# Issue the expert down-projection weights from SyncE, interleaved with the up-projection weights, instead of from GpSimd

## The chip, the cores and the metric

One NeuronCore of one Trainium2 chip runs the whole program in one launch. The metric is device time in microseconds (us). The matrix engine is TensorE (PE in the profile), the vector engine DVE, the activation engine ACT, GpSimd POOL and SyncE SP. The profile gives what the clock of TensorE was granted as a share of 2.4 GHz: 1.00, or 0.50 for 1.2 GHz.

## What is computed

Two layers of a trunk over 256 tokens of width 1024, in float32. Each layer is a mixer (mLSTM and gated MLP), then a channel mixer: a dense SwiGLU in layer 0, a top-2-of-8 mixture of experts in layer 1. The change touches the last only:

```python
def swiglu(t, w1, w3, w2):
    return (jax.nn.silu(t @ w1.astype(t.dtype)) * (t @ w3.astype(t.dtype))) @ w2.astype(t.dtype)

def moe_ffn(h, w_router, w1, w3, w2):
    ...
    for e in range(N_EXPERTS):
        out = out + combine[:, e:e + 1].astype(t.dtype) * swiglu(t, w1[e], w3[e], w2[e])
    return out.reshape(B, S, D)
```

One expert has w1 and w3 of 1024 x 3584 and w2 of 3584 x 1024, all float32. All eight experts are read, 352 MB.

## The kernel before

**Tiling.** The up weights (w1, w3) of an expert come in N13 = 28 *up items* of 1024 KB, 128 partitions x 4 rows x 512 columns; the down weights (w2) in N2 = 28 *down blocks* of 512 KB, 128 x 1024. An item goes DRAM -> ring buffer in SBUF -> two rounded fp32r parts -> TensorE. ACT makes the high part by a copy (`high13` line 571 for an up item, `high2` line 578 for a down block), DVE the low part by a subtraction (`low13` line 821, `low2` line 827), and TensorE multiplies high x high, low x high and high x low: 12 matmuls of 512 columns for an up item (line 1543), 6 for a down block (line 1564). The tokens of an expert are gathered into 128 slots by one-hot matmuls (line 1504) and scattered back (line 1518).

**Rings.** There are R13 = 4 buffers for up items and R2 = 4 for down blocks. A load into a ring buffer waits until DVE has made the low part of the item four earlier, which counts the semaphores `w13_lo` or `w2_lo`. The high parts have HI = 4 buffers each, the low parts LO = 2, and these are given free by TensorE.

**Order of the work.** There is no scheduler: each engine has its own program, written out by hand, and runs it in order. Within an expert TensorE takes up item c and then down block c-5 (LAG = 5); at the seam between experts, up items 0 to 4 of the next go with down blocks 23 to 27 of the last. For the first expert up items 0 to 4 are taken alone. ACT and DVE prepare the same sequence one or two items ahead. At the head of the first expert, ahead of its loop, ACT does these in this order (lines 749 to 755):

```python
            nc.scalar.activation(spare[:], ident[0:1, 0:1], ACT.Silu)
            for m in range(2):
                high2(0, W2_MOE + m)
            high13(0, W13_MOE + 4)
            silu(0, 0)
            high13(0, W13_MOE + 5)
            high13(0, W13_MOE + 6)
```

**Queues.** SP issues all up items (line 427) and GpSimd all down blocks (line 526), so the two streams are issued independently of each other. GpSimd issues down blocks 0 to 3 of the first expert before its share of the mixer of layer 1 (the loop `for i in range(R2)`, line 529), as soon as the last blocks of the dense mixer have left the ring, and goes on with block 4 after the router's norm (line 539). Up item and down block numbers in this document count from 0 within the first expert, unless another is named.

Of the kernel before, what the change touches and what calls it, by code (L numbers as in the profile page):

```python
# [28 lines left out]
P = 128  # L29
# [7 lines left out]
DFF, DFE, E = 2752, 3584, 8  # L37
# [6 lines left out]
NJ = E * (SEQ // PASS)  # L44
KH = KD // 2
R13, R2 = 4, 4
HI, LO = 4, 2
MIX = 6
W13_MOE = 2 * (2 * MIX + ND)
W2_MOE = 2 * ND  # L50
N13 = 28
N2 = DFE // P
NB = DFE // 512
LAG = 5
# [20 lines left out]
def trunk(nc, x, mix_norm_g, w_in, conv_w, conv_b, w_q, w_k, w_v, w_if, b_if, skip_m,  # L75
# [4 lines left out]
    with ctx:  # L80
# [3 lines left out]
        def sem(name):  # L84
            return ctx.enter_context(nc.semaphore(name))
# [3 lines left out]
        w13_wide = [w[:].rearrange("p k w f -> p k (w f)") for w in w13]  # L89
        w2 = [sb(f"w2_{i}", [P, D]) for i in range(R2)]  # L90
# [105 lines left out]
        last_ij = sb("last_ij", [1, 1], i32)  # L196
# [13 lines left out]
        s_wsp = sem("wsp_loaded")  # L210
        w13_rdy = [sem(f"w13_loaded_{i}") for i in range(R13)]
        w2_rdy = [sem(f"w2_loaded_{i}") for i in range(R2)]
        s_const = sem("constants_made")
        s_prm_ps = sem("params_transposed")
        s_prmT = sem("params_in_sbuf")
# [80 lines left out]
        route_r = sem("routing_ready")  # L296
# [7 lines left out]
        w13_lo = sem("w13_low_ready")  # L304
        s13_used = sem("w13_parts_used")
        w2_hi = sem("w2_high_ready")
        w2_lo = sem("w2_low_ready")
# [41 lines left out]
        def _(sp):  # L349
# [27 lines left out]
            for name, ap in (("mix_norm_g", mix_norm_g), ("ffn_norm_g", ffn_norm_g),  # L377
                             ("conv_b", conv_b), ("skip_m", skip_m),
                             ("mh_norm_g", mh_norm_g), ("gm_out_g", gm_out_g)):
                r, n = ROWS[name]  # L380
                sp.dma_start(prm[r:r + n, :], ap.rearrange("l (k p) -> (l k) p", p=P)).then_inc(s_prm, 16)
            r, n = ROWS["conv_w"]
            sp.dma_start(prm[r:r + n, :], conv_w.rearrange("l j (k p) -> (l j k) p", p=P)).then_inc(s_prm, 16)
            r, n = ROWS["b_sp"]
# [22 lines left out]
            for u in range(ND):  # L407
                wd = dense_width(u)
                for a in range(2):
                    n = ring_slot(2 * w13_item(0, MIX + u) + a)  # L410
# [6 lines left out]
                load_w_in(1, i)  # L417
            load_w_out(1)

            def load_expert(j, e):  # L420

                for c in range(N13):
                    b, w, a = c // 4, (moe_w1, moe_w3)[c % 4 // 2], c % 2
                    n = (W13_MOE + c) % R13

                    sp.wait_ge(w13_lo, j * N13 + (W13_MOE + c - R13 + 1))
                    sp.dma_start(w13_wide[n],
                                 w[0, bass.ds(e, 1), a * KH * P:(a + 1) * KH * P, b * 512:(b + 1) * 512]
                                 .rearrange("e (k p) f -> p (e k) f", p=P)).then_inc(w13_rdy[n], 32)

            load_expert(0, 0)
            with sp.Fori(1, E) as e:
                load_expert(e, e)
            sp.wait_ge(lg_ps, 1)
            sp.dma_start(fgb, final_norm_g.rearrange("(a d) -> a d", a=1).to_broadcast((P, D))
                         ).then_inc(s_fgb, 16)
# [1 line left out]
            last_step = sp.value_load(last_ij[0:1, 0:1], min_val=E - 1, max_val=NJ - 1)  # L438
            with sp.If(last_step >= E):
                with sp.Fori(0, E) as e:  # L440
                    load_expert(e + E, e)
            with sp.Else():
                sp.nop()
            for t in range(NT):
# [5 lines left out]
        @block.gpsimd  # L450
        def _(pool):
            links = [0]

            def link(ins):

                links[0] += 1
                ins.then_inc(pool_chain, 1)
                pool.wait_ge(pool_chain, links[0])

            nc.gpsimd.memset(ident[:], 0.0)  # L460
            nc.gpsimd.memset(ones_pp[:], 1.0)
            nc.gpsimd.memset(neg_half[:], -0.5)
            link(nc.gpsimd.memset(sel[:], 0.0))
            nc.gpsimd.affine_select(out=ident[:], in_=ident[:], compare_op=ALU.not_equal, fill=1.0,
                                    base=0, pattern=[[-1, P]], channel_multiplier=1)
            nc.gpsimd.affine_select(out=before[:], in_=ones_pp[:], compare_op=ALU.is_gt, fill=0.0,
                                    base=0, pattern=[[1, P]], channel_multiplier=-1)
            nc.gpsimd.affine_select(out=sel[:], in_=sel[:], compare_op=ALU.not_equal, fill=1.0,
                                    base=0, pattern=[[-1, H], [0, P]], channel_multiplier=1)
            nc.gpsimd.iota(slot_no[:], pattern=[[1, PASS]], base=0,  # L470
                           channel_multiplier=0, allow_small_or_imprecise_dtypes=True)
            nc.gpsimd.iota(expert_no[:], pattern=[[0, NT], [1, E]], base=0,
                           channel_multiplier=0, allow_small_or_imprecise_dtypes=True
                           ).then_inc(s_const, 1)

            def rsqrt(n):

                pool.wait_ge(var_r, n + 1)
                nc.gpsimd.tensor_tensor(rstd[:], var[:], neg_half[:, 0:NT], ALU.pow).then_inc(rstd_r, 1)

            def mixer(l):
                rsqrt(2 * l)
                pool.wait_ge(gvar_r, l + 1)
                nc.gpsimd.tensor_tensor(grstd, gvar, neg_half[:, 0:NT], ALU.pow).then_inc(grstd_r, 1)
                pool.wait_ge(s_small, 64 + 32 * l)
                for t in range(NT):
                    pool.wait_ge(vn_r, NT * l + t + 1)
                    nc.gpsimd.tensor_tensor(v_gate[:, t, :], v_gate[:, t, :], gvb[:], ALU.mult
                                            ).then_inc(vg_r, 1)

                pool.wait_ge(qkv_ps, 8 * l + 4)
                for h in range(H):
                    ins = nc.gpsimd.tensor_scalar(xcT[:, h, :], xcT[:, h, :], col("skip_m", l * H + h),
                                                  None, ALU.mult)
                ins.then_inc(skip_r, 1)
                pool.wait_ge(yvar_r, l + 1)
                nc.gpsimd.tensor_tensor(yrstd, yvar, neg_half[:, 0:NT], ALU.pow).then_inc(yrstd_r, 1)

                pool.wait_ge(wexp_r, 2 * (l + 1))
                for b in range(2):  # L500
                    d = wS[:, :, 256 * b:256 * b + P]
                    nc.gpsimd.affine_select(out=d, in_=d, compare_op=ALU.is_ge, fill=0.0, base=0,
                                            pattern=[[0, H], [1, P]], channel_multiplier=-1
                                            ).then_inc(wmask_r, 1)
                pool.wait_ge(hvar_r, l + 1)
                nc.gpsimd.tensor_tensor(hrstd, hvar, neg_half[:, 0:NT * H], ALU.pow).then_inc(hrstd_r, 1)  # L506

            mixer(0)
            rsqrt(1)

            def w2_slot(m, j=0):


                if m >= R2:
                    pool.wait_ge(w2_lo, j * N2 + (m - R2 + 1))
                return m % R2

            for m in range(2 * ND):
                n = min(P, DFF - m * P)
                i = w2_slot(m)  # L520
                pool.dma_start(w2[i][0:n, :], dense_w2[0, m * P:m * P + n, :]).then_inc(w2_rdy[i], 16)

            def load_w2(j, e, i):

                n = w2_slot(W2_MOE + i, j)
                pool.dma_start(w2[n][:], moe_w2[0, bass.ds(e, 1), i * P:(i + 1) * P, :]  # L526
                               .rearrange("a p d -> p (a d)")).then_inc(w2_rdy[n], 16)

            for i in range(R2):
                load_w2(0, 0, i)  # L530
            mixer(1)

            pool.wait_ge(num_ps, L * H)
            pool.dma_start(gainb, ffn_norm_g[1:2, :].to_broadcast((P, D))).then_inc(s_gain, 16)
            rsqrt(3)
            pool.wait_ge(s_gain, 16)
            pool.wait_ge(xs_a, 1)
            nc.gpsimd.tensor_tensor(xs[:, 0, :], xs[:, 0, :], gainb, ALU.mult).then_inc(xs_p, 1)
            for i in range(R2, N2):
                load_w2(0, 0, i)  # L540
            with pool.Fori(1, E) as e:
                for i in range(N2):
                    load_w2(e, e, i)
            pool.wait_ge(route_r, 1)
            last_step = pool.value_load(last_ij[0:1, 0:1], min_val=E - 1, max_val=NJ - 1)
            with pool.If(last_step >= E):
                with pool.Fori(0, E) as e:
                    for i in range(N2):
                        load_w2(e + E, e, i)
            with pool.Else():  # L550
                pool.nop()
            pool.wait_ge(var_r, 5)
            nc.gpsimd.tensor_tensor(rstd[:], var[:], neg_half[:, 0:NT], ALU.pow).then_inc(rstd_r, 1)

# [2 lines left out]
        def _(act):  # L557
# [15 lines left out]
            def high2(j, m):  # L573


                act.wait_ge(w2_rdy[m % R2], j * (16 * N2 // R2) + 16 * (m // R2 + 1))
                act.wait_ge(s2_used, j * N2 + (m + 1))
                nc.scalar.activation(s2h[:, m % HI], w2[m % R2][:], ACT.Copy).then_inc(w2_hi, 1)  # L578

# [107 lines left out]
            for u in range(ND):  # L687

                n = 2 * w13_item(0, MIX + u)
# [5 lines left out]
                p = 2 * (u % 2)  # L695
# [37 lines left out]
            last_step = act.value_load(last_ij[0:1, 0:1], min_val=E - 1, max_val=NJ - 1)  # L733
# [892 lines left out]
```

## Time and profile before

| | |
|---|---|
| time, median of 3 runs | 1447.67 us (1446.79 to 1448.41) |
| the profiled execution: its own time | 1449.66 us |
| its span, first to last instruction | 1448.0 us |
| TensorE busy | 1402.8 us (97%) |
| DVE, ACT, POOL busy | 1130.5, 898.9, 169.0 us |
| mean granted TensorE clock | 0.979 |
| moved by DMA | 417.91 MB, 289 GB/s over the span |

Times in the rows count from the start of the span. The expert stage runs from about 440 us to 1430 us. The ends of matmuls are modelled: a matmul shows 0.39 us and the next starts 0.23 us after it, so the distance of the starts tells the pace. The time of a load from issue to landing is not shown for the 1024 KB items; their landing is seen where ACT waited for one. The names hT_h, arena and the like in a row are the program's names for storage that several stages share; every ring buffer is called w. The router and gathering at 430 to 445 us use the same engines.

### The profile page before, as it was taken

What the parts mean: (1) busy time and instruction counts of PE and PEld (TensorE: products, weight loads), DVE (VectorE), ACT (ScalarE), POOL (GpSimd) and SP (SyncE); (2) the same over time, 40 slices, a digit from 0 to 9 for tenths busy, and PEclk for the clock granted to TensorE, in tenths of its full rate; (3) what the DMA queues carried; (4) which work ended last, traced back from release to release, by engine and by line L of the source; (5) the groups of instructions that cost most, each with busy time, mean ns of one, the idle gap of its engine ahead of it and who ended that gap; (6) DMA issues with size and microseconds to landing.
All of it is one profiled execution on the core that took longest, in us unless ns stands there. A gap on an engine that the chain in (4) does not pass through costs nothing.

```text
span 1448.0 us, 20350 instructions
## 1 busy us (share of the span) xinstructions
PE 1402.8 (97%) x7117; PEld 1192.7 (82%) x7117; DVE 1130.5 (78%) x1078; ACT 898.9 (62%) x841; POOL 169.0 (12%) x288
## 2 busy tenths in 40 slices
PE   7998999989989999999999999999999999999995
PEld 6878999989867888888888888888888888888884
DVE  5666445546668988987988898898889889879885
ACT  5544344433637767667777667677677767667772
POOL 0211000002010111111111111111111111111110
PEclk9899999999999999999999999999999999999997
DMA  8236655634336998999999999899989989999992
GB/s 286 103 117 204 220 187 168 200 115 146 98 121 209 365 376 331 356 382 360 343 364 372 332 352 379 335 369 361 373 331 360 377 322 366 379 369 335 361 349 73
DMA packets 199299, 417.91 MB, mean 289 GB/s; under 512 B 13100, under 2 KB 39828, under 8 KB 199252
## 3 DMA queue, kind: packets, MB, share of 16 engines
q1 hardware_dynamic: 163748, 288.04, 56.4%
q0 software_dynamic: 35504, 129.25, 23.5%
q8 instruction: 29, 0.48, 0.1%
q14 instruction: 18, 0.15, 0.0%
HBM read 416.21 MB, written 1.05 MB: 288 GB/s over the span
## 4 chain that ended last, share of the span: by engine, by line
PE 91%; DVE 3%; issue 2%; SPq 1%; ACT 1%; POOL 1%; DMA 1%; POOLq 0%; DVEq 0%; ACTq 0%
PE pb L1543 42%; PE pb L1564 20%; PE pb L1243 20%; PE pb L1504 2%; PE pb L1551 2%; PE pb L1250 1%; PE pb L1518 1%; PE pb L1325 1%; PE pb L1307 1%; DVE s13l L821 1%; DMA w<-in_w_in 1%; POOL arena L506 1%; DVE arena L979 0%; DVE x_sb L1032 0%; DVE arena L999 0%
## 5 line engine op out<-in xcount | busy, mean ns | idle before, releaser
L821 DVE TENSOR_TENSOR s13l<-w,s13h 128x2048 fp32r<-128x2048 f32 x270 | 616.9, 2285 | 60.7 <-ACT s13h L571 29.9
L571 ACT ACTIVATE s13h<-w 128x2048 fp32r<-128x2048 f32 x270 | 516.0, 1913 | 42.4 <-DMA w<-in_moe_w 34.1
L1543 PE MATMUL pb<-s13h,hT_h 128*128 128x512 f32 x896 | 355.0, 396 | 0.1
L1543 PE MATMUL pb<-s13h,hT_l 128*128 128x512 f32 x896 | 349.4, 390 | 0.0
L1543 PE MATMUL pb<-s13l,hT_h 128*128 128x512 f32 x896 | 348.7, 389 | 0.0
L827 DVE TENSOR_TENSOR s2l<-w,s2h 128x1024 fp32r<-128x1024 f32 x246 | 299.8, 1219 | 5.6 <-ACT s2h L578 4.1
L578 ACT ACTIVATE s2h<-w 128x1024 fp32r<-128x1024 f32 x246 | 258.2, 1051 | 7.1 <-DMA w<-in_moe_w 7.0
L526 POOL DMA_DIRECT2D w<-in_moe_w x224 | 118.4, 529 | 898.8 <-DVE s2l L827 886.0
L1543 PEld LDWEIGHTS pb<-s13h,hT_l 128*128 128x128 f32 x896 | 168.2, 188 | 36.0
L1543 PEld LDWEIGHTS pb<-s13h,hT_h 128*128 128x128 f32 x896 | 168.3, 188 | 33.5 <-DVE s13l L821 0.7
L1543 PEld LDWEIGHTS pb<-s13l,hT_h 128*128 128x128 f32 x896 | 168.5, 188 | 33.2
L747 ACT ACTIVATE gT_h<-pb 128x512 fp32r<-128x512 f32 x56 | 33.5, 599 | 181.0 <-PE pb L1551 181.0
L1564 PE MATMUL pb<-s2h,gT_h 128*128 128x512 f32 x448 | 138.1, 389 | 1.5 <-DVE gT_l L1165 1.5
L1564 PE MATMUL pb<-s2h,gT_l 128*128 128x512 f32 x448 | 138.3, 390 | 0.0
L1564 PE MATMUL pb<-s2l,gT_h 128*128 128x512 f32 x448 | 137.9, 389 | 0.0
L1243 PE MATMUL pb<-hT_h,s13h 128*128 128x256 f32 (+1 forms) x416 | 117.8, 283 | 0.0
L1243 PE MATMUL pb<-hT_h,s13l 128*128 128x256 f32 (+1 forms) x416 | 117.6, 283 | 0.0
L1243 PE MATMUL pb<-hT_l,s13h 128*128 128x256 f32 (+1 forms) x416 | 117.6, 283 | 0.0
L1564 PEld LDWEIGHTS pb<-s2h,gT_h 128*128 128x128 f32 x448 | 83.9, 188 | 19.5 <-issue 1.7
L1564 PEld LDWEIGHTS pb<-s2h,gT_l 128*128 128x128 f32 x448 | 84.1, 188 | 17.5
L1564 PEld LDWEIGHTS pb<-s2l,gT_h 128*128 128x128 f32 x448 | 84.1, 188 | 17.5
L1165 DVE TENSOR_TENSOR gT_l<-pb,gT_h 128x512 fp32r<-128x512 f32 x56 | 38.7, 690 | 73.6 <-ACT gT_h L747 73.6
(224 smaller groups left out, 1458.0 us busy)
## 6 DMA issues: line engine op xcount, KB each, us to landing
w<-in_moe_w SPq DMA_DIRECT2D x224, 1024.0 KB
w<-in_moe_w POOLq DMA_DIRECT2D x224, 512.0 KB, 6.7
w<-in_dense_w SPq DMA_DIRECT2D x40, 512.0 KB
w<-in_w_in SPq DMA_DIRECT2D x16, 1024.0 KB
w<-in_dense_w POOLq DMA_DIRECT2D x21, 512.0 KB, 5.1
w<-in_w_out SPq DMA_DIRECT2D x8, 1024.0 KB
w<-in_dense_w SPq DMA_DIRECT2D x4, 384.0 KB
x_sb<-in_x SPq DMA_DIRECT2D x1, 1024.0 KB, 5.0
```

Of the source, the lines that this page charges most:

```text
L526: pool.dma_start(w2[n][:], moe_w2[0, bass.ds(e, 1), i * P:(i + 1) * P, :] .rearrange("a p d -> p (a d)")).then_inc(w2_rdy[n], 16)
L571: nc.scalar.activation(s13h[:, n % HI], w13_wide[n % R13], ACT.Copy).then_inc(w13_hi, 1)
L578: nc.scalar.activation(s2h[:, m % HI], w2[m % R2][:], ACT.Copy).then_inc(w2_hi, 1)
L747: nc.scalar.activation(eT_h, pb[:, 6, :].rearrange("p (b s) -> p b s", b=4), ACT.Copy).then_inc(gTh_r, 1)
L821: V.tensor_tensor(s13l[:, n % LO], w13_wide[n % R13], s13h[:, n % HI].bitcast(fp32), ALU.subtract).then_inc(w13_lo, 1)
L827: V.tensor_tensor(s2l[:, m % LO], w2[m % R2][:], s2h[:, m % HI].bitcast(fp32), ALU.subtract).then_inc(w2_lo, 1)
L1165: V.tensor_tensor(eT_l, pb[:, 6, :].rearrange("p (b s) -> p b s", b=4), eT_h.bitcast(fp32), ALU.subtract).then_inc(egT_r, 1)
L1243: ins = mm(out, x[a], w[b], start=start and i == 0, stop=stop and i == 2)
L1504: ins = mm(pb[:, 2 + i, (k % 4) * PASS:(k % 4 + 1) * PASS], xs[:, t, k * P:(k + 1) * P], onehot[:, t, :], start=t == 0, stop=t == NT - 1)
L1543: ins = mm(pb[:, q // 2, :], y[:, x, :], v[:, k, :], start=x == 0 and i == 0, stop=x == KD - 1 and i == 2)
L1551: ins = nc.tensor.transpose(pb[:, 6, i * P:(i + 1) * P], m_g[:, i * P:(i + 1) * P], ident[:])
L1564: ins = mm(pb[:, 4 + half, :], g[:, m % 4, :], w[:, half * 512:(half + 1) * 512], start=m == 0 and i == 0, stop=m == N2 - 1 and i == 2)
```

## The change

GpSimd issues no expert weight any more. SP issues both kinds, in the order in which TensorE takes them: after the load of up item c comes that of down block c-5, and at a seam the last five down blocks of the expert before. Each load still waits for the ring buffer that it writes: an up item for `w13_lo`, a down block for `w2_lo`. SP runs in order, so each load also waits for all loads written ahead of it. The down blocks of the experts get four landing semaphores of their own, `w2e_rdy`, which ACT's `high2` waits for. ACT, DVE and TensorE keep their order of work. The dense down blocks stay on GpSimd.

```diff
+            def load_down(j, e, i):
+
+                n = (W2_MOE + i) % R2
+                sp.wait_ge(w2_lo, j * N2 + (W2_MOE + i - R2 + 1))
+                sp.dma_start(w2[n][:], moe_w2[0, bass.ds(e, 1), i * P:(i + 1) * P, :]
+                             .rearrange("a p d -> p (a d)")).then_inc(w2e_rdy[n], 16)
+
+            for c in range(N13):
+                load_up(0, 0, c)
+                if c >= LAG:
+                    load_down(0, 0, c - LAG)
+            with sp.Fori(1, E) as e:
                 for c in range(N13):
...
+                    load_up(e, e, c)
+                    if c < LAG:
+                        load_down(e - 1, e - 1, N2 - LAG + c)
+                    else:
+                        load_down(e, e, c - LAG)
+            for i in range(N2 - LAG, N2):
+                load_down(E - 1, E - 1, i)
             sp.wait_ge(lg_ps, 1)
...
-            for i in range(R2):
-                load_w2(0, 0, i)
             mixer(1)
...
-            for i in range(R2, N2):
-                load_w2(0, 0, i)
-            with pool.Fori(1, E) as e:
-                for i in range(N2):
-                    load_w2(e, e, i)
...
             def high2(j, m):
 
 
-                act.wait_ge(w2_rdy[m % R2], j * (16 * N2 // R2) + 16 * (m // R2 + 1))
+                if m < W2_MOE:
+                    act.wait_ge(w2_rdy[m % R2], 16 * (m // R2 + 1))
+                else:
+                    act.wait_ge(w2e_rdy[m % R2], j * (16 * N2 // R2) + 16 * ((m - W2_MOE) // R2 + 1))
                 act.wait_ge(s2_used, j * N2 + (m + 1))
```

The first place is GpSimd before the change: the end of the dense down blocks, the first four expert blocks (L526), and then its part of the mixer of layer 1. In brackets stands the semaphore that a row waits for.

```order
L521 DMA w_0<-in_dense_w 128x1024 [waits w2_low_ready]
L521 DMA w_1<-in_dense_w 64x1024 [waits w2_low_ready]
L526 DMA w_2<-in_moe_w 128x1024 [waits w2_low_ready]
L526 DMA w_3<-in_moe_w 128x1024 [waits w2_low_ready]
L526 DMA w_0<-in_moe_w 128x1024 [waits w2_low_ready]
L526 DMA w_1<-in_moe_w 128x1024 [waits w2_low_ready]
L479 TENSOR_TENSOR rstd<-var,neg_half 128x2 [waits variance_ready]
```

These four loads leave that place, and nothing takes it. The second place is SP before the change, at the first expert's up items 4 to 8 (a 128x4x512 load is an up item).

```order
L427 DMA w_2<-in_moe_w 128x4x512 [waits w13_low_ready]
L427 DMA w_3<-in_moe_w 128x4x512 [waits w13_low_ready]
L427 DMA w_0<-in_moe_w 128x4x512 [waits w13_low_ready]
L427 DMA w_1<-in_moe_w 128x4x512 [waits w13_low_ready]
L427 DMA w_2<-in_moe_w 128x4x512 [waits w13_low_ready]
```

Here is the same place on SP after the change, up items 4 to 8 with down blocks 0 to 2 (128x1024).

```order
L427 DMA w_2<-in_moe_w 128x4x512 [waits w13_low_ready]
L427 DMA w_3<-in_moe_w 128x4x512 [waits w13_low_ready]
L435 DMA w_2<-in_moe_w 128x1024 [waits w2_low_ready]
L427 DMA w_0<-in_moe_w 128x4x512 [waits w13_low_ready]
L435 DMA w_3<-in_moe_w 128x1024 [waits w2_low_ready]
L427 DMA w_1<-in_moe_w 128x4x512 [waits w13_low_ready]
L435 DMA w_0<-in_moe_w 128x1024 [waits w2_low_ready]
L427 DMA w_2<-in_moe_w 128x4x512 [waits w13_low_ready]
```

Down block 0 now stands behind up item 5 and down block 1 behind up item 6. The third place is ACT at the head of the first expert, the same before and after but for the semaphores of the down blocks (shown as before).

```order
L749 ACTIVATE spare<-ident 1x1
L578 ACTIVATE s2h<-w_2 128x1024 [waits w2_parts_used,w2_loaded_2]
L578 ACTIVATE s2h<-w_3 128x1024 [waits w2_parts_used,w2_loaded_3]
L571 ACTIVATE s13h<-w_2 128x2048 [waits w13_parts_used,w13_loaded_2]
L742 ACTIVATE arena<-pb 128x512 [waits w13_parts_used]
L571 ACTIVATE s13h<-w_3 128x2048 [waits w13_parts_used,w13_loaded_3]
```

The high parts of down blocks 0 and 1 come ahead of that of up item 4, and this has not moved.

## Rows read from the trace of the kernel before

**Rows 1.** The page: busy time, granted clock and DMA share in 40 slices.

```profile
PE 1402.8 (97%) x7117; PEld 1192.7 (82%) x7117; DVE 1130.5 (78%) x1078; ACT 898.9 (62%) x841; POOL 169.0 (12%) x288
...
PEclk9899999999999999999999999999999999999997
DMA  8236655634336998999999999899989989999992
```

**Rows 2.** Busy time by stretch: PE, PEld, DVE, ACT, POOL; clock, DMA share, GB/s.

```profile
453.00:457.00 4.00, 4.00 (x20) 3.20 (x19) 3.04 (x3) 2.91 (x2) 0.00 (x0) 1.00 1.04 401
500.00:1400.00 900.00, 900.00 (x4188) 749.05 (x4187) 789.16 (x583) 642.51 (x551) 108.14 (x205) 1.00 0.97 358
```

**Rows 3.** Waits from 500 us on: total us, times, longest us.

```profile
POOL w L526 <- DVE s2l L827: 800.1, 208, 9.6
...
ACT s13h L571 <- DMA w<-in_moe_w: 30.7, 42, 1.9
...
PE pb L1518 <- DVE hT_l L1207: 2.0, 1, 2.0
...
PE pb L1564 <- DVE gT_l L1165: 1.5, 1, 1.5
```

**Rows 4.** Timeline of POOL: first, fourth and fifth expert down block issued.

```profile
289.35 0.57 POOL L526 DMA_DIRECT2D w<-in_moe_w  x1 [14.56 <-DVE s2l L827]
...
307.92 0.54 POOL L526 DMA_DIRECT2D w<-in_moe_w  x1 [2.12 <-DVE s2l L827]
...
460.58 0.62 POOL L526 DMA_DIRECT2D w<-in_moe_w  x1 [25.12 <-DVE s2l L827]
```

**Rows 5.** Timeline of SP: issue of up items 5, 6 and 7.

```profile
443.83 0.39 SPq L427 DMA_DIRECT2D w<-in_moe_w  x1
...
450.44 0.39 SPq L427 DMA_DIRECT2D w<-in_moe_w  x1
...
452.80 0.39 SPq L427 DMA_DIRECT2D w<-in_moe_w  x1
```

**Rows 6.** Timeline of ACT at the head of the first expert.

```profile
448.38 1.99 ACT L578 ACTIVATE s2h<-w 128x1024 fp32r<-128x1024 f32 x2
450.27 1.90 ACT L571 ACTIVATE s13h<-w 128x2048 fp32r<-128x2048 f32 x1
...
455.54 1.92 ACT L571 ACTIVATE s13h<-w 128x2048 fp32r<-128x2048 f32 x1 [1.09 <-DMA w<-in_moe_w]
```

**Rows 7.** Timeline of DVE there: low parts of items 2 and 3, then 4.

```profile
448.13 4.64 DVE L821 TENSOR_TENSOR s13l<-w,s13h 128x2048 fp32r<-128x2048 f32 x2
453.60 2.29 DVE L821 TENSOR_TENSOR s13l<-w,s13h 128x2048 fp32r<-128x2048 f32 x1 [0.83 <-PE pb L1543]
```

**Rows 8.** Timeline of PE: last matmul of up item 3, first of item 4.

```profile
455.82 0.39 PE L1543 MATMUL pb<-s13h,hT_l 128*128 128x512 f32 x1
456.05 0.40 PE L1543 MATMUL pb<-s13h,hT_h 128*128 128x512 f32 x1
```

**Rows 9.** Two pauses of PE, and the stretches (columns of rows 2) after them.

```profile
314.80 1.44 PE L1250 MATMUL pb<-arena,x_sb 128*128 128x128 f32 x5 [3.79 <-DVE arena L838]
...
424.81 1.39 PE L1250 MATMUL pb<-arena,x_sb 128*128 128x128 f32 x10 [3.81 <-DVE arena L838]
...
313.50:320.20 6.70, 5.40 (x25) 5.40 (x26) 4.27 (x7) 1.68 (x4) 0.72 (x1) 0.50 0.29 86
...
426.10:429.40 3.30, 3.30 (x17) 3.30 (x17) 1.75 (x4) 1.75 (x5) 0.00 (x0) 0.50 0.00 0
```

**Rows 10.** Timeline of PE at the end, at the granted clock 0.50.

```profile
1433.39 0.63 PE L1518 MATMUL pb<-hT_l,onehotT 128*128 128x512 f32 x1
1433.82 0.63 PE L1518 MATMUL pb<-hT_h,onehotT 128*128 128x512 f32 x1
```

**Rows 11.** Ring buffers: duration ns min/median/max; and landing of blocks, POOL.

```profile
L821 DVE TENSOR_TENSOR s13l<-w,s13h x270: 2272/2284/2295, 11.8 to 1413.0; 128x2048 fp32r<-128x2048 f32 x135
...
DMA to landing us min/median/max: 3.6/6.6/8.2
```

**Rows 12.** The end: last block issued, gain load's KB and landing, its use.

```profile
1418.48 0.53 POOL L526 DMA_DIRECT2D w<-in_moe_w  x1 [0.90 <-DVE s2l L827]
...
arena<-in_final_norm_g SPq DMA_DIRECT2D x1, 512.0 KB, 10.3
...
1438.73 2.48 DVE L1222 SCALAR_TENSOR_TENSOR x_sb<-x_sb,rstd,arena 128x1024 f32<-128x1024 f32 x2 [0.83 <-POOL rstd L553]
```

More of the change, by code:

```diff
@@ L212, in trunk @@
         w2_rdy = [sem(f"w2_loaded_{i}") for i in range(R2)]
+        w2e_rdy = [sem(f"expert_w2_loaded_{i}") for i in range(R2)]
         s_const = sem("constants_made")
@@ L418, in _, with load_up @@
             load_w_out(1)
-            def load_expert(j, e):
-                for c in range(N13):
[L423 to L433, printed above, removed]
+            def load_up(j, e, c):
+                b, w, a = c // 4, (moe_w1, moe_w3)[c % 4 // 2], c % 2
+                n = (W13_MOE + c) % R13
+                sp.wait_ge(w13_lo, j * N13 + (W13_MOE + c - R13 + 1))
+                sp.dma_start(w13_wide[n],
+                             w[0, bass.ds(e, 1), a * KH * P:(a + 1) * KH * P, b * 512:(b + 1) * 512]
+                             .rearrange("e (k p) f -> p (e k) f", p=P)).then_inc(w13_rdy[n], 32)
+            def load_down(j, e, i):
[8 more added lines that the diff above has]
+            with sp.Fori(1, E) as e:
+                for c in range(N13):
+                    load_up(e, e, c)
[5 more added lines that the diff above has]
+                load_down(E - 1, E - 1, i)
             sp.wait_ge(lg_ps, 1)
@@ L440, in _ @@
                 with sp.Fori(0, E) as e:
-                    load_expert(e + E, e)
+                    for c in range(N13):
+                        load_up(e + E, e, c)
+                        if c >= LAG:
+                            load_down(e + E, e, c - LAG)
+                    for i in range(N2 - LAG, N2):
+                        load_down(e + E, e, i)
             with sp.Else():
@@ L521, in _ @@
                 pool.dma_start(w2[i][0:n, :], dense_w2[0, m * P:m * P + n, :]).then_inc(w2_rdy[i], 16)
[L523 to L527, printed above, removed]
-            for i in range(R2):
-                load_w2(0, 0, i)
             mixer(1)
@@ L538, in _ @@
             nc.gpsimd.tensor_tensor(xs[:, 0, :], xs[:, 0, :], gainb, ALU.mult).then_inc(xs_p, 1)
-            for i in range(R2, N2):
-                load_w2(0, 0, i)
-            with pool.Fori(1, E) as e:
-                for i in range(N2):
-                    load_w2(e, e, i)
[L544 to L551, printed above, removed]
             pool.wait_ge(var_r, 5)
```

## The prediction

> **What bounds the kernel now.** I read the page first, for the busy share of each engine and its course over the run: TensorE is busy 97% of the span, and from slice 14 on the DMA engines are nearly full too [rows 1]. Two bounds lie close together, so the next view is the table of stretches. Between 500 and 1400 us TensorE is busy for 900.00 of 900 us at the full granted clock, while 358 GB/s come in and DVE works 789 of the 900 us [rows 2]. The waits decide between them: from 500 us on TensorE waits 2.0 us once and 1.5 us once, and both are dependencies of the last expert's tail; nowhere does it wait for a weight [rows 3]. GpSimd waits 800 us for ring buffers, so it has nothing to gain by losing its work. ACT waits 30.7 us for up items in 42 pieces of at most 1.9 us, and none of it reaches TensorE: it works ahead. So TensorE sets the end, it has no slack in the expert stage that could take up a delay, and a change of the load order can pay only where TensorE waits for loads, which is nowhere. A delay that reaches TensorE anywhere after 445 us is added to the end one for one.
>
> **Steady state: priced at nothing.** Along the stage, DVE makes low parts in the order up item n, down block n-5. SP's new list asks for exactly these in turn: up item n+4 waits for the low part of n, down block n-1 for that of n-5. So no load stands behind one whose buffer comes free later, and each is issued when it was before, plus at most one SP issue of 0.39 us [rows 5]. What hides such shifts is the ring: a buffer is refilled four items, about four TensorE steps of 18 matmuls x 0.23 = 4.1 us, before its next use, which is some 16 us, and a block takes at most 8.2 us to land [rows 11]. If that cover were gone, TensorE would wait by the excess on every item. On one queue an up item no longer shares the engines with the block behind it, so it lands up to 1.3 us sooner (512 KB at 401 GB/s [rows 2]) and the block lands later; both stay inside the cover. GpSimd's 224 issues go away under its own waiting: nothing.
>
> **The head of the first expert: the cost.** Down blocks 0 to 3 were issued at 289 to 308 us [rows 4], over 140 us ahead of their use, in a stretch with DMA to spare. Now block 0 stands behind up item 5 and block 1 behind up item 6. These two items are issued at 443.83 and 450.44 us [rows 5], each on a low part that the change does not touch: item 6 on the first of the pair that DVE starts at 448.13 [rows 7]. ACT, in order, must make the high parts of blocks 0 and 1 before that of up item 4: the pair starts at 448.38 and item 4 at 450.27, so 0.95 us for each block [rows 6]. What is queued behind them on ACT is item 4; DVE waits for it, and TensorE for DVE.
>
> Block 0: item 5 is alone on the queue and gets the 5.1 us of item 6 (issued at 450.44, ACT released at 455.54 [rows 5, 6]), so it lands at 448.9, and the block 1.3 us later at 450.2. Its high part, 1.8 us late, is done before what follows, and is not on the path.
>
> Block 1: issued at 450.44 + 0.39 = 450.83. Item 6 ahead of it lands at 455.5, and 512 KB more at 401 GB/s [rows 2] take 1.3 us: 456.85 us. Then 0.95 us for its high part, and item 4 starts on ACT at 457.8, where it started at 450.27. From there: 1.90 us on ACT [rows 6], about 0.1 us to hand over, 2.29 us on DVE [rows 7], 0.16 us to TensorE (DVE ends at 455.89, the matmul starts at 456.05 [rows 7, 8]): TensorE starts item 4 at 462.25. Before, it started at 456.05, 0.23 us after the matmul before it, without a pause [rows 8]. **The stall is 6.2 us.**
>
> The price hangs on block 1's landing, which no row of before shows, so I bound it. Were it not behind item 6 at all, it would take the shortest landing of a block, 3.6 us [rows 11]: 454.4, a stall of 3.8 us. At the longest, 8.2 us, it lands at 459.0, a stall of 8.4 us. I take 6.2: item 7 is issued only at 452.80 [rows 5], behind block 1 on the same queue, so the nearest row is the rate of this very stretch with SP's queue alone. Below zero is excluded: to cost nothing block 1 would have to land before 450.65, and it is issued at 450.83.
>
> The page DMA: Bandwidth & Descriptors of the Trainium skill (section Issuing engine by pattern, and its table of specifications) says that loads issued by SyncE are in general faster than those of GpSimd, with the first byte after 0.6 instead of about 1 us; by that block 1 might come some 0.4 us sooner than a GpSimd load, an estimate from this page, and the stall would be 5.8 us. It speaks for the change, but a faster start does not make up for an issue over 140 us later.
>
> **The clock.** TensorE pauses twice for 3.8 us just before, ending at 314.80 and 424.81; after them the granted clock is 0.50 until 320.2, and from 426.1 to 429.4 [rows 9]. That is 5.4 and 3.3 us of work at 1.2 GHz. A pause of 6.2 us is longer, so I expect the same. At that level a 512-column matmul takes 0.43 us instead of 0.23 [rows 8, 10], so t us at half give only 0.53 t of work and cost 0.47 t: 2.5 and 1.6 us. **I take 2.0 us.** It costs nothing if the clock stays, 3.1 us if all of 6.7 us fall behind the pause. TensorE: Matmul & The Clock Gate (the Trainium skill, section What's actually happening) says that the throttled state is the default and activity releases it; by that rule the sum has this term, without it the total would be 6.2 us. The two pauses of this trace agree with it.
>
> **After the head: nothing.** From item 4 on ACT, DVE and TensorE are all shifted alike. Items 6 and 7 and block 2 have landed meanwhile, item 8 is issued on item 4's low part as before, and the ring stands as it stood. **The end.** The load of the final gain now comes behind the last block on SP, at about 1419 instead of 1399 us plus the shift; it took 10.3 us in the thick of the traffic, and is used 20 us later, at 1438.73 [rows 12]. Cover of 10 us; without it the excess would stand at the end. The cost is nothing.
>
> **Sum.** 6.2 + 2.0 = 8.2 us, 1457.9 us against the profiled execution's own 1449.66 us (span 1448.0). The median of the runs is 2.0 us below that execution, so I put the sum on it: 1447.67 + 8.2 = 1455.9 us. The bounds are 3.8 + 0 = 3.8 us (1451.5) and 8.4 + 3.1 = 11.5 us (1459.2). A difference under 0.2%, 2.9 us, is about what a measurement of this kernel cannot tell from none.
>
> **Rivals.** *One queue carries less than two.* With all weights on SP's queue the stage would become bound by DMA. It needs 358 GB/s [rows 2]; SP's queue alone brought 401 GB/s at 453 to 457 us, GpSimd being silent until 460.58 [rows 4]. That speaks against. It decides below 358 GB/s, and each per cent under it costs some 9.8 us of the stage's 985: 1466 us and more with the head. Chance 0.05.
>
> *The delay is taken up.* TensorE starts late but something later had waited anyway, and the total stays within 0.2%, at about 1448 us. It needs slack of over 5 us on TensorE after 462 us; its waits there are 3.5 us in all, and they sit in the tail's own dependencies, which shift along [rows 3]. The same result would come if ACT's wait for block 1 were short after all, against the two issue times. Chance 0.07.
>
> *Faster.* GpSimd's writing of descriptors and its second queue slow the other engines, and without them DVE and the loads free TensorE from its last waits. DVE's low part takes 2272 to 2295 ns all over the run, whether GpSimd issues or not [rows 11], so at most 12 ns in 2284 are to be had there, and TensorE waits for DVE 3.5 us in all [rows 3]. It decides only if the head costs nothing and all 3.5 us go: 1444.2 us. Section SWDGE vs HWDGE vs iDMA of DMA: Bandwidth & Descriptors in the Trainium skill says that GpSimd writes its descriptors into SBUF, where DVE can hold it off, and that loads of SyncE are immune to this. Chance 0.04.
>
> **How the numbers follow.** The forecast, a stall at item 4 with or without the clock's term, has 0.84, all of it slower. With the single queue 0.89 is slower, 0.07 the same, 0.04 faster. The range runs over the forecast's own bounds, 1451.5 to 1459; the other cases outside it hold 0.16, and within it the bounds of the landing are wide.
>
> **What would show it.** In the profile after: SP issuing a down block behind items 5 and 6, at about 444 and 451 us; ACT L578 waiting for DMA until about 450 and 457 us; DVE's low part of item 4 ending near 462 and one idle time of 6 us before TensorE's 49th expert matmul of L1543; granted clock 0.50 for some us behind it; afterwards the same pace, and no new waits of TensorE. It is wrong if block 1 lands before 452 us, if TensorE waits for weights again and again (the single queue), or if the stage after 470 us is shorter than before.

## The result and the profile after

The change makes the kernel about 0.2% slower: 1450.88 us median against 1447.83 us, ratio 1.0023 (95% interval 1.0013 to 1.0033, so 1.9 to 4.8 us). The direction and the pause in front of item 4 were forecast; the time of 1455.9 us and the lower bound of 1451.5 us were too high. The profiled execution took 1450.54 us, its span is 1448.8 us.

The queue first. SP's timeline after, at the head of the first expert, has up item 5, down block 0, item 6 and block 1 (L435 is now the down block's load), against [rows 5]:

```profile
440.98 0.39 SPq L427 DMA_DIRECT2D w<-in_moe_w  x1
441.41 0.49 SPq L435 DMA_DIRECT2D w<-in_moe_w  x1
447.25 0.39 SPq L427 DMA_DIRECT2D w<-in_moe_w  x1
447.68 0.49 SPq L435 DMA_DIRECT2D w<-in_moe_w  x1
```

ACT's timeline at the same place, against [rows 6] (L582 is the high part of a down block, L572 that of an up item):

```profile
447.34 1.06 ACT L582 ACTIVATE s2h<-w 128x1024 fp32r<-128x1024 f32 x1 [2.06 <-DMA w<-in_moe_w]
453.62 1.06 ACT L582 ACTIVATE s2h<-w 128x1024 fp32r<-128x1024 f32 x1 [5.22 <-DMA w<-in_moe_w]
454.58 1.89 ACT L572 ACTIVATE s13h<-w 128x2048 fp32r<-128x2048 f32 x1
```

Block 1 is picked up 5.94 us after its issue; item 4 stands behind it. DVE and PE, against [rows 7, 8]:

```profile
456.51 2.29 DVE L825 TENSOR_TENSOR s13l<-w,s13h 128x2048 fp32r<-128x2048 f32 x1 [6.69 <-ACT s13h L572]
...
452.66 0.39 PE L1547 MATMUL pb<-s13h,hT_l 128*128 128x512 f32 x1
458.86 0.79 PE L1547 MATMUL pb<-s13h,hT_h 128*128 128x512 f32 x1 [5.80 <-DVE s13l L825]
```

TensorE idles 5.80 us. The stretches after, with the columns of [rows 2]:

```profile
456.70:463.40 6.70, 4.54 (x11) 3.58 (x12) 6.04 (x4) 3.86 (x3) 0.00 (x0) 0.50 0.51 176
500.00:1400.00 900.00, 900.00 (x4189) 749.09 (x4188) 788.79 (x583) 641.64 (x550) 0.00 (x0) 1.00 0.97 358
```

The granted clock is 0.50, that is 1.2 GHz, from before the pause ends until 463.4 us, and TensorE is at work for 4.5 us of that. From 463.5 us on it is 1.00 again. From 500 to 1400 us nothing has changed but GpSimd's column: TensorE 900.00 of 900 us and 358 GB/s, as in [rows 2].

What I had not looked at stands at the very end. After its last work each engine runs a closing drain and then a semaphore instruction, both of which the profile puts on line 80; each row shows length (ns) and start. Before, GpSimd and SP:

```profile
L80 POOLq DRAIN  x1: 9838/9838/9838, 1437.9 to 1437.9; - x1
...
L80 SPq DRAIN  x1: 79/79/79, 1444.5 to 1444.5; - x1
L80 SPq EVENT_SEMAPHORE  x1: 17/17/17, 1448.0 to 1448.0; - x1
```

And after:

```profile
L80 POOLq DRAIN  x1: 2697/2697/2697, 1442.4 to 1442.4; - x1
...
L80 SPq DRAIN  x1: 13/13/13, 1448.6 to 1448.6; - x1
L80 SPq EVENT_SEMAPHORE  x1: 17/17/17, 1448.7 to 1448.7; - x1
```

Before the change GpSimd is done at 1437.9 + 9.8 = 1447.8 us, 3.2 us after SP has seen the output stored and drained. SP's closing semaphore instruction comes only then, at 1448.0, and that ends the run. After the change GpSimd is done at 1445.1, 3.5 us ahead of SP, and SP's comes 0.1 us behind its drain. So the run now ends with the stores. The sums over both traces, from their timelines:

| | before | after | difference |
|---|---|---|---|
| first matmul of the expert stage | 444.64 | 441.69 | -2.9 |
| from there to the first of item 4 | 11.41 | 17.17 | +5.8 |
| from there to the last up matmul (L1543 / L1547) | 962.86 | 964.87 | +2.0 |
| from there to the end of the span | 29.11 | 25.08 | -4.0 |
| span | 1448.0 | 1448.8 | +0.8 |

The last row but one holds the drain (3.2 us) and the clock in the tail, at half from 1433.0 us in the one trace and 1443.1 us in the other. From the last up matmul to SP's drain it is 24.8 us (24.85) in the trace after, and also (24.81) in the one other trace with a half clock behind the pause (block 1 behind item 7, below); in all others but the failed experiment's it is 25.2 to 25.9 us. So some 0.6 us of the cost at the head seems to come back there; no run tests this by itself. The first row turned out to be chance (below).

### The profile page after: what moved, and what is told of

Same layout as the page of the kernel before. It is cut to its first block, busy times and chain, and to the rows that moved or that the text cites. A ratio compares the mean times of both kernels' runs of the same rounds, so it can differ in the third digit from the quotient of the medians.

```text
span 1448.8 us, 20322 instructions
## 1 busy us (share of the span) xinstructions
PE 1400.7 (97%) x7117; PEld 1191.1 (82%) x7117; DVE 1130.4 (78%) x1078; ACT 898.0 (62%) x841; POOL 50.6 (3%) x64
## 4 chain that ended last, share of the span: by engine, by line
issue 70%; PE 24%; DVE 3%; SPq 1%; POOL 1%; ACT 1%; DMA 1%; DVEq 0%; POOLq 0%; ACTq 0%
PE pb L1247 20%; PE pb L1254 1%; PE pb L1329 1%; PE pb L1311 1%; DMA w<-in_w_in 1%; POOL arena L528 1%; DVE s13l L825 0%; DVE arena L983 0%; DVE x_sb L1036 0%; DVE arena L1003 0%; SPq L397 0%; PE pb L1359 0%; PE pb L1318 0%; PE pb L1348 0%; ACT xs L591 0%
## 5 line engine op out<-in xcount | busy, mean ns | idle before, releaser
L572 ACT ACTIVATE s13h<-w 128x2048 fp32r<-128x2048 f32 x270 | 515.6, 1912 | 50.9 <-DMA w<-in_moe_w 38.6
L1547 PE MATMUL pb<-s13h,hT_h 128*128 128x512 f32 x896 | 356.1, 397 | 5.8 <-DVE s13l L825 5.8
L1547 PE MATMUL pb<-s13h,hT_l 128*128 128x512 f32 x896 | 350.0, 391 | 0.0
L1547 PE MATMUL pb<-s13l,hT_h 128*128 128x512 f32 x896 | 349.5, 390 | 0.0
L582 ACT ACTIVATE s2h<-w 128x1024 fp32r<-128x1024 f32 x246 | 258.5, 1052 | 10.0 <-DMA w<-in_moe_w 10.0
L1547 PEld LDWEIGHTS pb<-s13h,hT_h 128*128 128x128 f32 x896 | 168.8, 188 | 39.6 <-DVE s13l L825 6.5
L1547 PEld LDWEIGHTS pb<-s13h,hT_l 128*128 128x128 f32 x896 | 168.7, 188 | 36.1
L1547 PEld LDWEIGHTS pb<-s13l,hT_h 128*128 128x128 f32 x896 | 169.0, 189 | 33.3
L1247 PEld LDWEIGHTS pb<-hT_l,s13h 128*128 128x128 f32 (+1 forms) x416 | 78.9, 190 | 0.4
```

The lines of the kernel that those rows point to most:

```text
L572: nc.scalar.activation(s13h[:, n % HI], w13_wide[n % R13], ACT.Copy).then_inc(w13_hi, 1)
L1247: ins = mm(out, x[a], w[b], start=start and i == 0, stop=stop and i == 2)
L1547: ins = mm(pb[:, q // 2, :], y[:, x, :], v[:, k, :], start=x == 0 and i == 0, stop=x == KD - 1 and i == 2)
```

## The experiments

Theory A: 5.8 us of pause and 2.0 us of clock are paid at the head, and over 3 us come back in the closing drain. B: the head costs only some 3 us and the end gives nothing. C: the mixer of layer 1 got faster, since GpSimd issues nothing at 289 to 308 us.

**SP issues blocks 0 to 3 early.**

```diff
             for c in range(N13):
                 load_up(0, 0, c)
-                if c >= LAG:
+                if c == LAG - 1:
+                    for i in range(R2):
+                        load_down(0, 0, i)
+                if c >= LAG + R2:
                     load_down(0, 0, c - LAG)
```

> The changed kernel, but SP issues down blocks 0 to 3 of the first expert right behind up item 4 (about 418 us), ahead of the wait for item 5. Theory A: the change costs about 7.7 us at the head (a 5.8 us pause of TensorE and about 2.0 us at the half clock behind it) and gives back about 3.3 us at the end, where GpSimd's closing drain ends the run before (9.8 us long) and no longer does after (2.7 us). Then this kernel keeps the gain and drops the cost: no pause ahead of item 4, no half clock in the stage, about 1443.5 us, 0.3% faster than before. Rival B: the head costs only the 3 us by which the change was slower and the end gives nothing: about 1447.8 us, the same as before. Rival C: the mixer of layer 1 is faster once GpSimd issues nothing at 289 to 308 us (2.9 us less up to 441 us in the profile after): then the low time too, but with the saving seen ahead of 441 us and not in the drain.

Measured: 1444.02 us, ratio to the kernel before 0.9973 (0.9963 to 0.9984). By the ratio that is 3.9 us below the kernel before (2.3 to 5.4), and its drain accounts for 3.2. No pause at item 4, no half clock from 441 to 1430 us, GpSimd's drain 2.70 us. The stage begins at 442.6 us and runs from its first up matmul to its last in 973.96 us, against 982.04 us after the change and 974.27 before it: 8.1 us less than after, of which 5.8 are the pause. B falls.

**GpSimd issues blocks 0 to 3 early, SP the rest.** ACT passes their landing on to the new semaphores.

```diff
-                if c >= LAG:
+                if c >= LAG + R2:
                     load_down(0, 0, c - LAG)
...
+            for i in range(R2):
+                n = (W2_MOE + i) % R2
+                pool.wait_ge(w2_lo, W2_MOE + i - R2 + 1)
+                pool.dma_start(w2[n][:], moe_w2[0, 0:1, i * P:(i + 1) * P, :]
+                               .rearrange("a p d -> p (a d)")).then_inc(w2_rdy[n], 16)
             mixer(1)
...
+            for m in range(W2_MOE, W2_MOE + R2):
+                act.wait_ge(w2_rdy[m % R2], 16 * (m // R2 + 1))
+                act.sem_inc(w2e_rdy[m % R2], 16)
             for m in range(2):
                 high2(0, W2_MOE + m)
```

> The changed kernel, but GpSimd issues down blocks 0 to 3 of the first expert where it did before the change (289 to 308 us), SP all others. GpSimd then issues 27 loads instead of 23. Theory A: as the run with SP's early issue, about 1443.5 us, the closing drain near 2.7 us, no pause at item 4. Rival C (GpSimd's four issues at 289 to 308 us slow the mixer of layer 1): about 2.9 us slower than the run with SP's early issue, about 1446.5 us. Rival B: 1447.8 us.

Measured: 1442.66 us, ratio 0.9964 (0.9951 to 0.9977), not apart from the run above. With GpSimd's four early loads back in place the stage begins at 441.6 us, as early as in the trace after (441.7). C falls. This is the kernel before with 220 of its loads moved to SP. Its up matmuls take the same 974.27 us as before, and its drain, 3.02 us for 27 loads, no longer ends the run. The medians differ by 5.0 us (3.3 to 7.1), more than the 3.2 us of the drain. Part of that goes with the clock: the executions with a mean granted clock of 0.983 span 1443.9 to 1444.3 us before and 1440.4 to 1441.3 us here, some 3.5 us apart. What makes up the rest is not shown.

**ACT takes item 4 first.** Loads as in the changed kernel.

```diff
             nc.scalar.activation(spare[:], ident[0:1, 0:1], ACT.Silu)
-            for m in range(2):
-                high2(0, W2_MOE + m)
             high13(0, W13_MOE + 4)
             silu(0, 0)
             high13(0, W13_MOE + 5)
+            for m in range(2):
+                high2(0, W2_MOE + m)
             high13(0, W13_MOE + 6)
```

> The changed kernel with its loads as they are, but ACT makes the high parts of up items 4 and 5 (and the silu) ahead of those of down blocks 0 and 1. Block 1 still lands at about 453.6 us. Theory A: the pause comes from item 4 standing behind block 1 on ACT; now item 4 is ready in time, block 1 is needed only later, and the pause goes: about 1443.5 us, the half clock in the stage gone too. Rival: the queue itself is late at the head (1 MB and 0.5 MB loads one behind the other), and TensorE pauses at a later item instead, for about as long: 1450.9 us.

Measured: 1444.55 us, ratio 0.9978 (0.9969 to 0.9987), no pause at item 4, and 974.20 us from the first up matmul to the last. ACT's timeline in this run, from item 5 on, then blocks 0 and 1:

```profile
450.45 1.91 ACT L572 ACTIVATE s13h<-w 128x2048 fp32r<-128x2048 f32 x1
452.25 1.05 ACT L582 ACTIVATE s2h<-w 128x1024 fp32r<-128x1024 f32 x1
456.39 1.06 ACT L582 ACTIVATE s2h<-w 128x1024 fp32r<-128x1024 f32 x1 [3.09 <-DMA w<-in_moe_w]
```

ACT still waits 3.1 us for block 1, and it costs nothing, since items 4 and 5 are through. The late load alone was harmless; what stood behind it made the pause.

**Block 1 ahead of item 6, and behind item 7.** These move block 1 by one place in SP's list, and so vary when it lands. The first:

```diff
-                if c >= LAG:
+                if c == LAG:
+                    load_down(0, 0, 0)
+                    load_down(0, 0, 1)
+                if c >= LAG + 2:
                     load_down(0, 0, c - LAG)
```

> The changed kernel, but at the head SP issues down block 1 right behind block 0, ahead of up item 6 instead of behind it. Theory A: block 1 then lands about 1.3 us behind block 0, near 448.6 us by the times of the run after, item 4 starts on ACT at about 449.5, and TensorE's pause shrinks from 5.8 to about 0.7 us, with no half clock behind it: total about 1444.6 us. Rival (SP's loads are late at the head whatever their order): item 6 or 7 comes late instead and the pause of about 5 us stays, 1450.9 us.

Measured: 1443.3 us, ratio 0.9964 (0.9948 to 0.998). Block 1 is picked up 1.26 us behind block 0, and the pause is

```profile
457.14 0.50 PE L1550 MATMUL pb<-s13h,hT_h 128*128 128x512 f32 x1 [0.46 <-DVE s13l L828]
```

with the granted clock full from there to the tail. The second:

```diff
-                if c >= LAG:
+                if c == LAG + 2:
+                    load_down(0, 0, 1)
+                if c >= LAG and c != LAG + 1:
                     load_down(0, 0, c - LAG)
```

> The changed kernel, but at the head SP issues down block 1 behind up item 7 instead of behind item 6. Theory A, the pause is block 1's landing plus 5.4 us of work behind it: block 1 lands 2.7 us later (near 456.2 us), the pause grows from 5.8 to about 8.5 us, and the clock's part stays near 2 us: total 2.7 us above the changed kernel, about 1453.6 us. Rival (the pause is set by something else, such as item 6's landing): 1450.9 us, pause 5.8 us.

Measured: 1456.86 us, ratio 1.0064 (1.0045 to 1.0083). PE's first matmul of item 4, and the stretch around it:

```profile
463.38 0.80 PE L1549 MATMUL pb<-s13h,hT_h 128*128 128x512 f32 x1 [8.49 <-DVE s13l L827]
...
458.60:468.70 10.10, 5.32 (x13) 4.05 (x14) 6.23 (x4) 6.49 (x5) 0.00 (x0) 0.50 0.41 149
```

Block 1 is picked up 8.94 us after block 0 instead of 6.28, which is 2.66 us more, and the pause grows by 2.69 us to 8.49. Now 5.3 us of work fall to the half clock instead of 4.5, so the trace's stage is 3.2 us longer than after the change (985.2 against 982.04). By that this kernel should be 3.0 + 3.2 = 6.2 us above the kernel before (5.1 to 8.0 with the interval of the changed kernel); its own interval says 6.5 to 12.0. They overlap, and agree no more closely than that; the median is 3.3 us above the 1453.6 us expected, of which 0.5 us is clock in the trace (3.2 us instead of 2.7) and the rest is not explained.

**224 and 448 loads of 32 bytes on GpSimd,** added to the first experiment, ask what the closing drain goes by. They fill a buffer that nothing reads. With 224, four in flight at a time (the lines that declare the buffers are left out):

```diff
+            for i in range(56):
+                for k in range(4):
+                    if i:
+                        pool.wait_ge(s_tiny[k], 16 * i)
+                    pool.dma_start(tiny[k][:], final_norm_g[0:8].rearrange("(a d) -> a d", a=1)).then_inc(s_tiny[k], 16)
+            for k in range(4):
+                pool.wait_ge(s_tiny[k], 16 * 56)
             pool.wait_ge(var_r, 5)
```

> The run with SP's early issue, with 224 loads of 32 bytes added on GpSimd from about 432 us on, four in flight at a time, so that the last is done long before the end (near 750 us by four per some 5 us). GpSimd issues 247 loads in all, as before the change, but moves next to nothing. If the closing drain goes by the number of loads: about 2.7 + 224 x 0.032 = 9.8 us long, it ends 3.3 us or so behind SP, and the total is about 1447.3 us, the time of the kernel before. If it goes by bytes, packets of weights or by how late the last load is: 2.7 us long, total about 1444.0 us.

Measured: 1446.4 us, ratio 0.9989 (0.9976 to 1.0002), against 0.9973 without the added loads; the two intervals overlap, so it is the trace that decides. The last added load is issued at 713 us, over 700 us before the end, and moves next to nothing; still the drain is

```profile
L80 POOLq DRAIN  x1: 8916/8916/8916, 1432.9 to 1432.9; - x1
...
L80 SPq DRAIN  x1: 13/13/13, 1439.1 to 1439.1; - x1
```

and ends 2.7 us after SP. Bytes and lateness are out as its main cause. The 0.92 us by which 247 loads of the kernel before drain longer, 9.84 us, may still come from them. Each added load but the first four also brings a wait of GpSimd, as the weights' loads did, and this is not told apart from the load itself.

> The same with 448 loads of 32 bytes. By the number of loads: closing drain about 2.7 + 448 x 0.032 = 17 us, total about 1454.5 us. If the drain has a ceiling: 9.8 us, about 1447.3 us. If it goes by bytes or lateness: 2.7 us, about 1444.0 us.

Measured: 1445.4 us, ratio 0.9978 (0.9966 to 0.999), a drain of 6.79 us with 471 loads, which ends 0.6 us after SP. Neither a drain in proportion (17 us) nor a ceiling (9.8 us) was right. Two more points, one execution each, with 56 and 112 added loads:

> As the run with 224 added loads of 32 bytes, but with 56 (79 loads in all on GpSimd). The closing drain took 2.70 us with 23 loads, 3.02 with 27, 8.92 with 247 and 6.79 with 471. If it grows with the loads and then saturates or starts anew: by the slope of the first two, 0.08 us a load, 7.2 us; by a straight line from 23 to 247 loads, 4.3 us. If it does not depend on the number at all but on the loop or code that issues them: 2.7 us.

> As the run with 224 added loads of 32 bytes, but with 112 (135 loads in all on GpSimd). By a straight line from 23 to 247 loads: closing drain of 5.8 us. By 0.08 us a load without a ceiling: 11.7 us. By a ceiling of about 9 us: 9 us.

Measured: a drain of 7.28 us with 79 loads and of 10.30 us with 135, ending 1.1 and 4.1 us after SP; the kernels took 1445.92 and 1447.45 us, beside 1448.5 for the kernel before. The points are 2.70 (23), 3.02 (27), 7.28 (79), 10.30 (135), 8.92 (247, small), 9.84 (247, as before the change), 6.79 (471); with the same loads issued in the same way it comes out the same to 0.01 us from trace to trace. Up to 79 it is 0.08 us a load. What makes it fall again beyond 135 stays open.

An earlier form issued the 224 small loads one by one, each waiting for the last:

> The run with SP's early issue, with 224 loads of 32 bytes into an unused buffer added on GpSimd, one after the other from about 432 us on, as many loads as it issued for the experts before. They are over some hundred us ahead of the end. It tells what lengthens GpSimd's closing drain. If the number of its loads does: drain near 9.8 us and the total 3.3 us above the run with SP's early issue, about 1446.8 us. If it is their bytes or packets, or how late the last one is issued: drain near 2.7 us and about 1443.5 us.

Measured: 1482.08 us, ratio 1.0238 (1.0217 to 1.0259). It did not test what it should: beside the weights each load took some 4.6 us, GpSimd was busy with them until 1470 us, and the final norm, queued behind them, waited. The drain was 8.68 us here too.

**The kernel before once more.**

> The kernel before once more, unchanged, for a second profile. If the 2.9 us by which the profile after reached the head of the expert stage sooner are chance (where the half clock falls in the mixers), this profile may start that stage anywhere from 441 to 445 us, and its closing drain is again near 9.8 us and ends the run. If GpSimd's early loads slow the mixer of layer 1, it starts at 444.6 us again.

Measured: 1448.83 us. The stage begins at 443.7 us, and

```profile
L80 POOLq DRAIN  x1: 9837/9837/9837, 1437.1 to 1437.1; - x1
```

the drain again ends the run, 3.2 us after SP's. Over all profiled executions the stage begins between 439.7 and 445.2 us, and this goes with how long the granted clock was at half ahead of it. Summed over each trace, that is 30.7 us where the stage begins at 439.7 us, 37.5 us in four traces that begin it at 441.4 to 441.8 (the one after, and the one with GpSimd's early loads, among them), 41.0 us in five at 442.6 to 444.2 (this one among them), and 44.4 us in three at 444.6 to 445.2 (the one before, and two with no early load on GpSimd). So the 2.9 us between the traces before and after say nothing of the change.

## Why the prediction missed

**What bounds the kernel: right.** TensorE sets the stage's pace before and after, at 900.00 of 900 us.

**Steady state at nothing: right.** No wait of TensorE for a weight from 470 us on, and the same 358 GB/s on one queue. The Trainium skill says in DMA: Bandwidth & Descriptors, section Rules for kernel authors, that spreading loads over issuing engines does not add bandwidth, since all run on the same 16 DMA engines; by that moving them cannot take any away either, and both traces agree.

**The head: right, its size nearly so.** Forecast 6.2 us by block 1's landing 6.0 us after its issue; measured 5.80 us with 5.94. The runs with block 1 ahead of item 6 (0.46 us) and behind item 7 (8.49 us) follow its landing, and the run with ACT's order changed shows that the order on ACT makes it a pause. The Trainium skill advises in the same section of DMA: Bandwidth & Descriptors to issue a load early and wait for it late; moving block 1's issue from 291 to 448 us went against it, and undoing that alone gave back 8.1 us of the stage by the trace.

**The clock: right.** Forecast 2.0 us, measured 4.5 us of work at 1.2 GHz and 2.0 us more from item 4 to the last up matmul. That it hit to the tenth is luck: it was the middle between 1.6 and 2.5 us from two other pauses. After the longer pause it was 5.3 us of work at that level; after 0.46 us the clock did not fall.

**The failed step: the end, "The cost is nothing", and with it "GpSimd's 224 issues go away under its own waiting: nothing".** I checked at the end only that the final gain's load was covered (it was: issued at 1423.1, landed 6.1 us later). I took SP's stores for the last thing in the run. In truth GpSimd's closing drain was, 9.84 us long after 247 loads, ending 3.2 us after SP. With 23 loads it takes 2.70 us and is hidden. This term of -3.2 us was missing from the sum, and a gain at that place from the rivals. With it the sum is 6.2 + 2.0 - 3.2 = 5.0 us, 1452.7 us, inside the stated range, and with the measured pause 4.6 us, inside the measured 1.9 to 4.8 but near its upper end; of the 1.3 us down to the measured 3.3, some 0.6 may be the shorter tail seen in the traces, and the rest stays open. It was to be read before the change: SP's drain starts at 1444.5 us, after the output has landed, and the span ends at 1448.0.

**The rivals.** That one queue carries less fell. That something takes up the delay came nearest by its number: not slack on TensorE, as I had put it, but a gain elsewhere. The faster rival had the right engine, GpSimd relieved of its loads, with the wrong mechanism: DVE's low part takes the same time with and without GpSimd's loads (2.29 us in the rows of both traces).

## What to carry to other kernels

When loads move to another queue, look first at the first round: a load that used to run ahead through an idle stretch now waits for the loads written before it, and it costs what stands behind its consumer. Keep the early loads early, or let the consumer take first what TensorE needs first. And read the end of the trace to its last instruction: if an engine's closing drain ends after the output is stored, what that engine did hundreds of microseconds ago is on the path. Both versions that keep the first four blocks early and SP's queue for the rest, 1442.66 and 1444.02 us, beat the kernel before and the changed one, and so do the two that only move block 1 ahead of item 6 (1443.3 us) or item 4 ahead of the blocks on ACT (1444.55 us).

## What the runs showed of the hardware

GpSimd's closing drain depends on how many loads GpSimd has issued in the run (with their waits), and little if at all on their size or on how long ago they landed: 2.70 us after 23, 7.28 after 79, 10.30 after 135, 8.68 to 9.84 after 247, 6.79 after 471. It grows up to 135 loads and is shorter again after 247 and 471, for a reason that no run shows. Each small load that waited for the one before took some 4.6 us beside the weights' traffic. The start of the expert stage moves by 5.6 us over the profiled executions, with the time at the half clock ahead of it (30.7 to 44.4 us), so the profiled executions of two kernels can't be subtracted span from span; stretch by stretch they can.
